# Gate and up of the next expert ahead of down, earlier gathers, and pool groups in reverse order

## The diff under test

TensorE issues gate and up of expert e+1 ahead of the turn of the hidden block and down of expert e. The first gate and up is cut in two halves, with the turn of block 1 between them. ScalarE and VectorE take gate and up of the next expert accordingly, gathers are issued up to four experts ahead of the scatter beside them, and the requests for the first down matrices move behind those of gate and up. In the front the four pool groups are projected and summed in the order 3, 2, 1, 0, all four are taken ahead of the attention, and splits of the first gate matrix move from its first units to later ones.

```diff
@@ SyncE
-            for e in range(EXPERTS):
+            sp.wait_ge(wide_made, 1)
+            load_wide(PAIR_RING)
+            for e in range(1, EXPERTS):
                 if e + PAIR_RING < EXPERTS:
                     sp.wait_ge(wide_made, e + 1)
                     load_wide(e + PAIR_RING)
-                if e + DOWN_RING < EXPERTS:
+                if e <= EARLY:
+                    sp.wait_ge(down_made, e)
+                    load_down(e - 1 + DOWN_RING)
+                if EARLY <= e < EXPERTS - DOWN_RING:
                     sp.wait_ge(down_made, e + 1)
                     load_down(e + DOWN_RING)
@@ GpSimd
-            for g in range(KW):
-                pool.wait_ge(u_out, 2 * (g + 1))
+            for n, g in enumerate(GROUP_ORDER):
+                pool.wait_ge(u_out, 2 * (n + 1))
...
             gather(1)
+            for e in range(2):
+                reached(eT_made, e + 1)
+                gather(e + 2)
             for e in range(EXPERTS):
-                if e + 2 < EXPERTS:
-                    reached(eT_made, e + 1)
-                    gather(e + 2)
+                if e + 4 < EXPERTS:
+                    reached(eT_made, e + 3)
+                    gather(e + 4)
                 scatter(e)
@@ ScalarE
+            take_gate(1, 0, rstd[:, 0:1])
             for e in range(EXPERTS):
-                take_gate(e + 1, e % 2, rstd[:, e:e + 1])
+                if e + 1 < EXPERTS:
+                    act.wait_ge(hid_done, e + 1)
+                    take_gate(e + 2, 1 - e % 2, rstd[:, e + 1:e + 2])
@@ TensorE
             turn_x(0)
+            pair_there(0)
+            wide(1, 0, 0, range(KD // 2))
+            pe.wait_ge(gathered[1], 16)
+            turn_x(1)
+            wide(1, 0, 0, range(KD // 2, KD))
             for e in range(EXPERTS):
                 odd = e % 2
-                pe.wait_ge(pair_loaded[e % PAIR_RING], 32 * (e // PAIR_RING + 1))
-                wide(e + 1, odd, e % PAIR_RING)
                 if e + 1 < EXPERTS:
-                    pe.wait_ge(gathered[1 - odd], 16 * ((e + 1) // 2 + 1))
-                    turn_x(1 - odd)
+                    pair_there(e + 1)
+                    wide(e + 2, 1 - odd, (e + 1) % PAIR_RING)
...
                 turn_hidden(e + 1, odd)
+                if e + 2 < EXPERTS:
+                    pe.wait_ge(gathered[odd], 16 * (e // 2 + 2))
+                    turn_x(odd)
                 pe.wait_ge(down_loaded[e % DOWN_RING], 16 * (e // DOWN_RING + 1))
-                if e >= 1:
-                    pe.wait_ge(y_ready, e)
+                if e >= 2:
+                    pe.wait_ge(y_ready, e - 1)
                 down(e + 1, odd, e % DOWN_RING)
@@ VectorE
-            for g in range(2):
-                pool_group(g)
-                split_low(("gate", 0, 0), (g,))
+            for n in range(2):
+                pool_group(GROUP_ORDER[n])
+                split_low(("gate", 0, 0), (n,))
+            pool_group(GROUP_ORDER[2])
...
+            pool_group(GROUP_ORDER[3])
             dve.wait_ge(poolT_made, 1)
...
                 weigh(n)
-                if n == 0:
-                    pool_group(2)
-                if n == 3:
-                    pool_group(3)
-                if n in (1, 2):
-                    split_low(("gate", 0, 0), (n + 1,))
                 if n in (14, 15):
-                    split_low(("out", 0, 0), (n - 14,))
+                    split_low(("gate", 0, 0), (n - 12,))
+                if n in (16, 17):
+                    split_low(("out", 0, 0), (n - 16,))
...
+            take_x(2, 1)
+            take_up(1, 0, rstd[:, 0:1])
             for e in range(EXPERTS):
-                take_up(e + 1, e % 2, rstd[:, e:e + 1])
                 take_hidden(e + 1, e % 2)
                 if e + 1 < EXPERTS:
-                    take_x(e + 2, 1 - e % 2)
+                    take_up(e + 2, 1 - e % 2, rstd[:, e + 1:e + 2])
+                if e + 2 < EXPERTS:
+                    take_x(e + 3, e % 2)
```

More of the change, by code:

```diff
@@ L70 @@
 LATE = 20
+EARLY = 4
 def attention_units():
@@ L86 @@
 CW = PAST + SAMP
+GROUP_ORDER = tuple(reversed(range(KW)))
 def keys_of(kind, b):
@@ L631, in _ @@
             store_rows(krow, qk_ready, 1, nk_prompt, nk_sample, k_stored)
-            for g in range(KW):
-                pool.wait_ge(u_out, 2 * (g + 1))
-                if g == 0:
+            for n, g in enumerate(GROUP_ORDER):
+                pool.wait_ge(u_out, 2 * (n + 1))
+                if n == 0:
                     pool.wait_ge(poolT_out, 1)
@@ L641, in _ @@
                     dst = ptmp[:, s % 2, :]
-                    if s == 0 and g >= 1:
-                        pool.wait_ge(pooled, g)
+                    if s == 0 and n >= 1:
+                        pool.wait_ge(pooled, n)
                     ins = pool.tensor_tensor(dst[:, lo:UW], source[:, lo:UW], source[:, lo - d:UW - d], ALU.add)
@@ L814, in _ @@
                     split_high("u", (t,))
-            for mt in range(KW):
-                b = 2 * mt
-                act.wait_ge(u_made, mt + 1)
+            for n, mt in enumerate(GROUP_ORDER):
+                b = 2 * n
+                act.wait_ge(u_made, n + 1)
                 first = BANK - ALL // 2
@@ L821, in _ @@
                 act.activation(U[:, mt, UW - SAMP:UW], banks(b, first + META + SEQ, first + ALL), ACT.Copy).then_inc(u_out, 1)
-                if mt < 3:
-                    split_high(("gate", 0, 0), (mt,))
-                if mt == 2:
+                if n < 2:
+                    split_high(("gate", 0, 0), (n,))
+                if n == 2:
                     act.activation(stat[:, 2, 7:8], stat[:, 2, 6:7], ACT.Sigmoid)
@@ L901, in _ @@
                     take_output(n - 4)
-                if n == 0:
-                    split_high(("gate", 0, 0), (3,))
-                if n in (14, 15):
-                    split_high(("out", 0, 0), (n - 14,))
+                if n in (12, 13):
+                    split_high(("gate", 0, 0), (n - 10,))
+                if n in (15, 16):
+                    split_high(("out", 0, 0), (n - 15,))
             act.wait_ge(pv_out, len(UNITS))
@@ L1075, in _ @@
                 project_tile("v", t, bank_of[2 * TILES + t])
-            for mt in range(KW):
-                if mt == 0:
+            for n, mt in enumerate(GROUP_ORDER):
+                if n == 0:
                     pe.wait_ge(rows_out, 2 * TILES)
                 else:
-                    pe.wait_ge(v_out, min(2 * mt, TILES))
-                columns(2 * mt, "u", mt, hn_hi, hn_lo, KD, ALL).then_inc(u_made, 1)
+                    pe.wait_ge(v_out, min(2 * n, TILES))
+                columns(2 * n, "u", mt, hn_hi, hn_lo, KD, ALL).then_inc(u_made, 1)
             for i in range(2 * TILES):
@@ L1217, in _ @@
             for g in range(KW):
-                pe.wait_ge(pooled, g + 1)
+                pe.wait_ge(pooled, KW)
                 if g == 0:
@@ L1349, in turn_x, with wide @@
                 last.then_inc(eT_made, 1)
-            def wide(done, odd, pair):
+            def wide(done, odd, pair, chunks=range(KD)):
                 pe.wait_ge(eT_out, done)
                 w = pairs[pair].rearrange("p m (k n) -> p k m n", n=F)
-                for k in range(KD):
+                for k in chunks:
                     for s in range(2):
@@ L1360, in wide @@
                                          skip_group_check=True)
-                last.then_inc(wide_made, 1)
+                if chunks[-1] == KD - 1:
+                    last.then_inc(wide_made, 1)
             def turn_hidden(done, odd):
@@ L1379, in down, with pair_there @@
                 last.then_inc(down_made, 1)
+            def pair_there(e):
+                pe.wait_ge(pair_loaded[e % PAIR_RING], 32 * (e // PAIR_RING + 1))
             pe.wait_ge(table_out, 1)
@@ L1383, in _ @@
             turn_x(0)
+            pair_there(0)
[3 more added lines that the diff above has]
+            wide(1, 0, 0, range(KD // 2, KD))
             for e in range(EXPERTS):
                 odd = e % 2
-                pe.wait_ge(pair_loaded[e % PAIR_RING], 32 * (e // PAIR_RING + 1))
-                wide(e + 1, odd, e % PAIR_RING)
                 if e + 1 < EXPERTS:
-                    pe.wait_ge(gathered[1 - odd], 16 * ((e + 1) // 2 + 1))
-                    turn_x(1 - odd)
+                    pair_there(e + 1)
+                    wide(e + 2, 1 - odd, (e + 1) % PAIR_RING)
+                if e == LATE + 2:
+                    pe.wait_ge(late_out, 1)
                 turn_hidden(e + 1, odd)
+                if e + 2 < EXPERTS:
+                    pe.wait_ge(gathered[odd], 16 * (e // 2 + 2))
+                    turn_x(odd)
                 pe.wait_ge(down_loaded[e % DOWN_RING], 16 * (e // DOWN_RING + 1))
-                if e >= 1:
-                    pe.wait_ge(y_ready, e)
+                if e >= 2:
+                    pe.wait_ge(y_ready, e - 1)
                 down(e + 1, odd, e % DOWN_RING)
@@ L1400, in _ @@
```

(10 more changed lines are left out.)

## The computation

```
hn = rms_norm(h);  u, q, k, v, g_pool, g_sb = split(hn @ w_in)
P  = multiscale_pool(u)      # 4 groups of 128 channels: causal mean over 2/4/8/16 frames, minus the frame
S  = stick_breaking(q, k, v) # 8 heads of 64
h  = h + (sigmoid(g_pool) * (P @ w_pool_out) + sigmoid(g_sb) * (S @ w_sb_out)) @ w_o
x  = rms_norm(h);  experts, weights = route(x)   # the best of 4 groups, then 2 of its 8 experts
h  = h + sum_k weights[k] * ((silu(x @ w_gate[e]) * (x @ w_up[e])) @ w_down[e])   # 32 experts, F = 512
```

## The kernel as it stood

| | before |
|---|---|
| median of the runs | 971.1 us |
| the profiled execution, its span | 969.44 us, 967.4 us |
| PE busy | 830.0 us (86%) |
| DVE, ACT, POOL busy | 276.5, 197.1, 135.2 us |
| bytes moved, mean rate over the span | 251.41 MB, 260 GB/s |
| PE idle ahead of down (L1375), of it for the down matrix | 73.4 us, 66.7 us |
| first gate and up (L1358) on PE | at 463.65 us, 8.78 us |
| turn of a gathered block (L1348) on PE | 0.75 us |

### Profiler output for the unedited kernel

The page is one execution under the profiler, slowest core; times in us unless marked ns, Lnnn a source line. Parts: engine busy times, 40 slices in busy tenths (PEclk is TensorE's granted clock), DMA queues, the critical chain, the costliest instruction groups (busy, mean ns, idle before and its releaser), DMA issues. The chain is left out here.

```text
span 967.4 us, 10738 instructions
## 1 busy us (share of the span) xinstructions
PE 830.0 (86%) x4578; PEld 519.7 (54%) x4578; DVE 276.5 (29%) x497; ACT 197.1 (20%) x336; POOL 135.2 (14%) x154
## 2 busy tenths in 40 slices
PE   4999997999999999996899998777869697779683
PEld 3777884679999998785333333222222242223221
DVE  4655129855322524364111111001012201010100
ACT  4422245756120323111100000000000000000000
POOL 5010025000000001202111222121212121112110
PEclk9999997999999999997899999878899998898897
DMA  9032234000303046936999999999999999999940
GB/s 321 19 138 88 87 120 157 2 2 1 131 1 131 18 158 214 423 147 270 381 409 409 412 410 405 417 415 407 416 410 416 412 417 408 416 409 413 408 167 12
DMA packets 51616, 251.41 MB, mean 260 GB/s; under 512 B 7539, under 2 KB 7587, under 8 KB 26992
## 3 DMA queue, kind: packets, MB, share of 16 engines
q1 hardware_dynamic: 39344, 228.92, 58.0%
q0 software_dynamic: 11184, 21.79, 7.8%
q10 hardware_dynamic: 1040, 0.00, 0.1%
HBM read 242.30 MB, written 15.59 MB: 267 GB/s over the span
## 5 line engine op out<-in xcount | busy, mean ns | idle before, releaser
L1375 PE MATMUL ps<-high_ring,hidT 128*64 128x512 f32 x512 | 141.1, 701 | 73.4 <-DMA high_ring<-in_w_down_dram 66.7
L1358 PE MATMUL ps<-ring,xT 128*64 128x512 f32 x768 | 170.8, 597 | 1.0 <-DVE xT L1724 1.0
L1731 DVE SCALAR_TENSOR_TENSOR hid<-ps,rstd,silu 128x256 f32<-128x256 f32 x32 | 15.5, 484 | 400.3 <-ACT silu L971 400.3
L1375 PEld LDWEIGHTS ps<-high_ring,hidT 128*64 128x64 f32 x512 | 41.9, 160 | 151.2 <-issue 79.5
L1358 PEld LDWEIGHTS ps<-ring,xT 128*64 128x64 f32 x768 | 58.7, 138 | 108.9 <-issue 108.9
L704 POOL DMA_INDIRECT out_y_dram<-yb,idx x32 | 50.4, 1575 | 401.9 <-ACT yb L975 401.9
L1051 PE MATMUL ps<-hnT_hi,ring_r 128*128 128x288 f32 x512 | 91.6, 296 | 0.1
L1051 PEld LDWEIGHTS ps<-hnT_hi,ring_r 128*128 128x128 f32 x512 | 75.9, 188 | 0.5 <-issue 0.5
L975 ACT ACTIVATE yb<-ps,wgt 128x512 f32<-128x512 f32 x32 | 22.0, 687 | 250.2 <-PE ps L1375 250.2
L436 DVE TENSOR_TENSOR ring_r<-ring,ring_r 128x1024 fp32r<-128x1024 f32 x48 | 58.3, 1240 | 14.8 <-ACT ring_r L428 14.8
L1358 PE MATMUL ps<-high_ring,xT 128*64 128x512 f32 x256 | 56.4, 592 | 0.0
(11 more groups left out here) (281 smaller groups left out, 1029.5 us busy)
## 6 DMA issues: line engine op xcount, KB each, us to landing
high_ring<-in_w_down_dram SPq DMA_DIRECT2D x32, 2048.0 KB, 35.5
ring<-in_w_gate_dram SPq DMA_DIRECT2D x24, 2048.0 KB, 30.1
ring<-in_w_up_dram SPq DMA_DIRECT2D x24, 2048.0 KB, 35.5
high_ring<-in_w_gate_dram SPq DMA_DIRECT2D x8, 2048.0 KB, 31.2
high_ring<-in_w_up_dram SPq DMA_DIRECT2D x8, 2048.0 KB, 35.0
ring<-in_w_in_dram SPq DMA_DIRECT2D x7, 2048.0 KB, 8.8
ring<-in_w_o_dram SPq DMA_DIRECT2D x2, 2048.0 KB, 10.4
ring<-in_w_in_dram SPq DMA_DIRECT2D x2, 1024.0 KB, 7.9
```

What stands on the lines that cost most here:

```text
L1358: last = pe.matmul(out, xT[:, odd, k % (KD // 2), k // (KD // 2), :], w[:, k, :, s * F // 2:(s + 1) * F // 2], start=(k == 0), stop=(k == ...
L1375: last = pe.matmul(banks(6 + odd, 0, BANK, SLOTS, s * SLOTS), hidT[:, k % (KF // 2), k // (KF // 2), :], w[:, k, s * HALF_D:(s + 1) * HALF ...
```

## Timing with the edit

The edit saved 1.0% of the run time.

| | before | after |
|---|---|---|
| median of the runs | 971.12 us (969.44 to 971.91) | 962.03 us (959.42 to 962.38) |
| ratio, 95% interval | | 0.9898 [0.9882, 0.9914] |
| the profiled execution, its span | 969.44, 967.4 us | 959.42, 957.4 us |

What follows compares the result with a forecast made beforehand. The prediction took weight loads, at about 412 GB/s, to set the expert stage's pace, so only its two ends and the front could gain. Sum: 971.1 - 4.5 + 1 - 1.6, about 966 us, range 961 to 970.5.

Steps and rivals of the forecast that it cites:

- 6.5 us at the end: End of the expert stage: the most gained if the scatter queue is quieter; 3 us otherwise, 4.5 taken.
- 2 in the attention: Attention's first units: upper end of 1.5 to 2 us regained from TensorE's 6.2 us of waits for VectorE's weights.
- nothing lost at the start: Start of the expert stage: leaves out the 1 us loss that the prediction charged for splitting the first gate and up.
- 4.5 less 1: Expert stage: 4.5 us gained at its end, 1 us lost at its start.
- the last down begin 7.5 us earlier: End of the expert stage: last matrix lands at an estimated 941.7, so the last down could begin some 7.5 us earlier.
- the chain of scatters: End of the expert stage: last scatter waits for the one before, issued at 941.92, goes out near 951.6; 3 us gained.
- the 1 us put down as lost at the start: Start of the expert stage: block 2's turn splits the first gate and up, freeing ring space about 1 us later.
- The middle of the expert stage: Expert loop: weight loads set the pace, so reordering TensorE's work inside it gains nothing by itself.
- The feared loss: Front: four-step pool group delays key copies, attention starts 6 us later, tail gives only 3: 974 us; slower 0.08.

## Afterwards

### Why the prediction was right, and where its sum was off

The forecast was faster, 966 us in a range of 961 to 970.5; the kernel went from 971.12 to 962.03 us (ratio 0.9898 [0.9882, 0.9914]). The direction held, and the place of the gain was misjudged. That the time lies in the range, 1 us above its low end, is in part luck: the best of the prediction's terms, 6.5 us at the end and 2 in the attention with nothing lost at the start, give 962.6 us, and the two changed stages come to 7.4 us in the profiles.

**Main cause: the attention lost 4.6 us, because VectorE, which sets the pace of its first units, was freed of other work and of GpSimd beside it.** The prediction gave the front 1.5 to 2 us, a part of the 6.2 us for which TensorE waited for VectorE's weights. That term was the one too small: even that wait fell by 3.9 us, to 2.3, and TensorE's direct wait is not all that VectorE costs there. VectorE was busy 16.94 of the 17.10 us of the first four units (a unit is one head pair and one block of queries), and in a chain like that what is taken from it counts, whoever is seen waiting. What left it: two pool groups, 1.64 us; two splits, 2.44 us, which come back in later units; and 3.97 us by which four operations with two operands in SBUF had been stretched while GpSimd made the four additions of the last pool group (2.23, 1.50, 2.20 and 3.03 us, against 1.27, 0.69, 1.22 and 1.81 for the same operations undisturbed). That is 1.64 + 3.97 = 5.6 us; some 0.5 us more were stretches beside GpSimd's scaling of the router's weights. From the first scan to the last VectorE was busy 6.02 us less (56.68 to 50.66) and idle 0.4 us more, so this part shrank by 5.61 us (65.25 to 59.64). Another 0.97 went in the last unit, 5.38 us before and 6.35 after, where TensorE's granted clock was 0.85 and 0.70; so 4.64 reached the matmuls behind the attention. With the front half of the change alone (the pool groups and splits) the kernel took 966.14 us (ratio 0.9946), and its attention 66.22 us instead of 70.63.

**The stretching was shown, not only read.** The kernel after, with eight GpSimd additions into scratch put beside the first units and nothing added to VectorE, took 971.09 us, about 9 more than without them. Its first four units took 17.20 us instead of 9.61, and VectorE was busy for 17.06 of them. The Trainium skill says on the page "SBUF — State Buffer", section "Who interferes with whom", that a VectorE instruction with two SBUF inputs contends with a GpSimd instruction that reads SBUF, since the second input comes through a shared read interface. This case's traces agree for multiplications, a subtraction and scans: 0.99 us (kernel before) and 0.96 us (eight additions) lost for each addition, which takes 1.2 us alone.

**The end of the expert stage gave 2.8 us, not 4.5 less 1.** The mechanism held: the last gate and up now run ahead of the last-but-one down, and loads keep their pace (405 to 420 GB/s in nearly every slice). The prediction let the last down begin 7.5 us earlier, bounded by the landing of its matrix. It missed that the last gate and up must wait for their own matrix, 467.8 us after the first gate and up began, and that TensorE's own chain from there is longer than what is left to load: 8.78 us from 924.15, a down from 933.91, the last down from 938.54, while the loads had moved their last bytes before 935. Counted from the first gate and up, the last down came 3.4 us earlier (482.2 against 485.6). Of the 8.78 us, 1.74 are the clock: the granted clock was 0.81 of full speed there, behind a wait of 2.57 us, and 1.00 in the kernel before, where the same work took 7.04 us. Then the chain of scatters, each of which waits for the landing of the one before, took back 0.6 us: 1.55 us lie between the last copy on ScalarE and the last scatter, 0.92 before. The prediction had named that chain, but with 8.9 us for a scatter and the last but one left where it was, at 941.92; its own figures add up to 950.8 for the last scatter, or 952.4 with the 1.55 us of issuing it, not 951.6. The 8.9 us are the median of all 32; with the loads nearly ended the last but one landed 4.5 us after its issue in the kernel before and 3.8 in the kernel after. And the last-but-one down now stands behind the last gate and up, so its scatter came 4.6 us later (482.9 us behind the first gate and up, 478.3 before). Of the 1 us put down as lost at the start the profiles show about half: the loads moved their last bytes some 478.4 us behind the start of the first gate and up, 477.9 before. The expert half alone (TensorE's order, requests, gathers) measured 966.69 us (ratio 0.9949 [0.9927, 0.9971]), with 3.0 us less in its stage.

**The middle of the expert stage gave nothing, as predicted.** TensorE's waits for down matrices, 66.7 us before, became waits for gate and up, 55.0 and 17.5 us, and 3.1 us for down. Here the wait for the load that sets the pace moved when the work was reordered; it did not go away.

**The feared loss did not come.** In the prediction's strongest case against, the four-step pool group, first in line, was to hold VectorE ahead of the key copies and start the attention 6 us later. Its additions ran beside TensorE's projections, where VectorE had been waiting anyway; VectorE had taken three groups by about 131 us, the key copies waited for TensorE until 133.88, and the first scan came 7.85 us behind the first key copy, as before. With the groups in the order 0 to 3, all still ahead of the attention, the four additions fall behind the last projection and the kernel took 964.48 us (ratio 0.9921).

**What is open.** The profiled execution after was also 2.55 us ahead when the attention began. That stretch holds no changed work up to 100 us, and the gap does not follow the change: with the expert half alone, whose front is the old one, the first scan came at 141.90 us, with the front half alone at 144.24. It goes with the granted clock from 20 to 42 us, which was 0.92 in the kernel before, with the front half alone and with the eight additions, and 1.00 in the kernel after, with the expert half alone and with the groups in the order 0 to 3; what sets that clock the runs do not show. The two changed stages account for 7.4 us in the profiles; the rest of the 9.1 us between the medians may be this stretch, or noise, which the runs do not settle.

### What to carry to other kernels

Where an engine is busy for nearly all of a stretch, price a change by that engine's own rows, not by how long others are seen to wait for it. Compare the same operation at two places in the trace: if it takes twice as long at one of them, look at what runs beside it; here it paid to move GpSimd's additions to where VectorE is waiting. When work is reordered ahead of a last load, follow the chain behind the load that now comes first, its own duration and clock included.

### What the hardware showed unexpectedly

Two scans over 384 columns took 1.80 us undisturbed, 3.03 us beside GpSimd's additions and 3.70 us in the run with eight of them. GpSimd's additions grew less: three in a row took 3.98 us alone and 5.42 us beside VectorE. ScalarE's operations there, which read the matmul results in PSUM, did not grow: 0.81 us over 768 columns in both kernels. The slower VectorE came with a lower clock of TensorE: over the first four units TensorE was busy 11.30 of 17.10 us before, at a granted clock of 0.60, and 8.10 of 9.61 after, at 0.82 (means of its two levels, 1.0 and 0.5 of full speed). Behind the first waits for VectorE it stood at 0.5 for some 13.5 us before and 3.5 us after.
